# X's transposes in two halves around the last product of each block, and the bias table's transfers on another queue

### What is the reference?

```python
x = x + gate * (merged @ w_out); x = rms_norm(x, g_final)          # first block
x = x + even_mixer(rms_norm_2(x, g), ...)                          # second block
x = x + swiglu(rms_norm_2(x, g), w_gate, w_up, w_down)
x = x + odd_mixer(rms_norm_2(x, g), w_qkv, ..., rel_table, w_out)
x = x + moe_swiglu(rms_norm_2(x, g), w_router, ...)
x = x + fox_mixer(rmsnorm(x, g), ...)                              # third block
x = x + nsa_mixer(rmsnorm(x, g), ...)
return rmsnorm(x, final_g)
```

### What was edited?

At six seams, the transposes of the first two pairs of X's column tiles are issued ahead of the last of the four parts of the closing product, and those of the other two pairs ahead of the third k-tile of the next product (at the router, ahead of its fifth). The rows that are merged in the first block get the same, with the spreading of the gate rows between two parts. ScalarE's and VectorE's work on the transposes is cut in the same two halves; one split of a weight on VectorE moves from behind the first addition to behind the last one; at the first seam it moves ahead of two multiplications, and two upper halves move ahead of the second square on ScalarE. The four transfers of the bias table are begun by SyncE ahead of a weight chunk instead of by ScalarE.

```diff
+        def early_tiles(pe, seam, T):
+            return {3: lambda: T.pe(pe, halves_ready(pe, seam), 0, 2)}
+        def late_tiles(pe, seam, T):
+            pe.wait_ge(x_half, 4 * seam + 3)
+            return lambda: T.pe(pe, halves_ready(pe, seam), 2)
         def norm_act(act, seam, T):
+            T.act(act, 0, 2)
             act.wait_ge(x_half, 4 * seam + 3)
             square(act, 0, X)
-            T.act(act)
+            T.act(act, 2)
             act.wait_ge(x_half, 4 * seam + 4)
             square(act, 1, X)
...
-        def add_to_x(dve, seam, last_part, before=lambda: None, beside=lambda: None):
+        def add_to_x(dve, seam, last_part, T, before=lambda: None, beside=lambda: None):
             before()
             for i, (half, tt) in enumerate(PARTS):
                 if i < 3:
                     dve.wait_ge(out_ps, 3 * seam + i + 1)
                 else:
+                    if T:
+                        T.dve(dve, 0, 2)
                     last_part()
                 xs = X[:, tt, half * 512:half * 512 + 512]
                 nc.vector.tensor_tensor(xs, bank[2 * tt + half][:, :], xs, ALU.add).then_inc(x_half, 1)
-                if i == 0:
-                    beside()
+            beside()
+            if T:
+                T.dve(dve, 2)
...
     Project.pe(..., late=None):
+                        if late and c == 0 and tt == 0 and k0 + k == 2:
+                            late()
     OutProduct.pe(..., between={}, late=None):
+                    if late and n == self.chunks[1][0]:
+                        late()
...
+                        if closing and k == 0 and PARTS.index((half, tt)) in between:
+                            between[PARTS.index((half, tt))]()
...
 SyncE, ahead of the load of chunk c_in2[2][1]:
+                    TM1.wait(sp)
+                    for j in range(2):
+                        for b in range(2):
+                            sp.dma_start(P[:, j, 3072:5120]..., t["rel"]...).then_inc(rel_in, 16)
...
 ScalarE, first seam:
             TM1.act(act)
-            TM1.wait(act)
-            for j in range(2):
-                for b in range(2):
-                    act.dma_start(P[:, j, 3072:5120]..., t["rel"]...).then_inc(rel_in, 16)
             OUT1.splits(act)
-            T2.act(act)
-            for tt in range(TT):
-                square(act, tt, X)
+            T2.act(act, 0, 2)
+            act.wait_ge(x_half, 3)
+            square(act, 0, X)
+            T2.act(act, 2)
+            split_until(act, c_in2[0][0][0] + SPLIT + 1)
+            act.wait_ge(x_half, 4)
+            square(act, 1, X)
...
 VectorE, first seam:
                 else:
+                    T2.dve(dve, 0, 2)
                     OUT1.wait(dve)
...
-            T2.dve(dve)
+            OUT1.splits(dve)
+            T2.dve(dve, 2)
             dve.wait_ge(gfin_in, 16)
             dve.wait_ge(x_half, 4)
             for tt in range(TT):
                 nc.vector.tensor_tensor(O[:, tt, :], X[:, tt, :], GAIN, ALU.mult).then_inc(y_half, 1)
-            OUT1.splits(dve)
...
 TensorE, one seam of six:
-            OUT2[1].pe(pe, first=False, closes=True)
-            T3.pe(pe, halves_ready(pe, 1))
+            OUT2[1].pe(pe, first=False, closes=True, between=early_tiles(pe, 1, T3))
+            late3 = late_tiles(pe, 1, T3)
...
 TensorE, router:
             for kt in range(KD):
+                if kt == 4:
+                    late5()
                 T5.wait_tiles(pe, kt + 1)
...
 TensorE, first block:
-            AUP1.pe(pe, closes=True)
-            pe.wait_ge(up_used, 4)
-            (two gate rows spread over the partitions)
-            TM1.pe(pe, lambda i: pe.wait_ge(merged, 2 if i < 2 else 4))
+            AUP1.pe(pe, closes=True, between={1: gate_rows_spread, 3: lambda: TM1.pe(pe, merged_ready, 0, 2)})
             pe.wait_ge(gate_set, 2)
-            OUT1.pe(pe, operand=TM1, closes=True)
-            T2.pe(pe, halves_ready(pe, 0))
+            OUT1.pe(pe, operand=TM1, closes=True, between=early_tiles(pe, 0, T2), late=lambda: TM1.pe(pe, merged_ready, 2))
```

More of the change, by code:

```diff
@@ L350, in __init__, with pe @@
                 base["turn_dve"] += self.nd
-            def pe(self, pe, ready=lambda i: None):
-                for i in range(self.n):
+            def pe(self, pe, ready=lambda i: None, first=0, end=None):
+                for i in range(first, self.n if end is None else end):
                     ready(i)
@@ L363, in pe, with act @@
                     last.then_inc(turn_ready, 1)
-            def act(self, act):
-                for i in range(0, self.n, 1 if self.split else 2):
+            def act(self, act, first=0, end=None):
+                for i in range(first, self.n if end is None else end, 1 if self.split else 2):
                     act.wait_ge(turn_ready, self.b + i + 1)
@@ L371, in act, with dve @@
                     last.then_inc(turn_act, 1)
-            def dve(self, dve):
-                for i in range(0 if self.split else 1, self.n, 1 if self.split else 2):
+            def dve(self, dve, first=0, end=None):
+                for i in range(first if self.split else 1, self.n if end is None else end, 1 if self.split else 2):
                     if self.split:
@@ L471, in __init__, with pe @@
                 base["proj_act"] += len(jobs)
-            def pe(self, pe, operand, beside={}, by_parts=0):
+            def pe(self, pe, operand, beside={}, late=None, by_parts=0):
                 steps = [(c, part) for part in range(2) for c in range(by_parts)]
@@ L530, in __init__, with pe @@
                 self.outs, self.part_ps = outs or (lambda half, tt: bank[2 * tt + half]), part_ps or out_ps
-            def pe(self, pe, first=True, last_=True, operand=None, closes=False):
+            def pe(self, pe, first=True, last_=True, operand=None, closes=False, between={}, late=None):
                 total = self.chunks[-1][1] + self.chunks[-1][2]
                 for n, k0, nk in self.chunks:
+                    if late and n == self.chunks[1][0]:
+                        late()
                     if operand:
@@ L1138, in halves_ready @@
             return ready
+        def early_tiles(pe, seam, T):
[3 more added lines that the diff above has]
+            return lambda: T.pe(pe, halves_ready(pe, seam), 2)
         def norm_act(act, seam, T):
+            T.act(act, 0, 2)
             act.wait_ge(x_half, 4 * seam + 3)
             square(act, 0, X)
-            T.act(act)
+            T.act(act, 2)
             act.wait_ge(x_half, 4 * seam + 4)
             square(act, 1, X)
-        def norm(dve, T):
-            T.dve(dve)
-            rms(dve)
-        def add_to_x(dve, seam, last_part, before=lambda: None, beside=lambda: None):
+        def add_to_x(dve, seam, last_part, T, before=lambda: None, beside=lambda: None):
             before()
@@ L1161, in add_to_x, with add_product @@
                 nc.vector.tensor_tensor(xs, bank[2 * tt + half][:, :], xs, ALU.add).then_inc(x_half, 1)
-                if i == 0:
-                    beside()
-        def add_product(dve, seam, stage):
-            add_to_x(dve, seam, lambda: stage.wait(dve), lambda: stage.early_splits(dve), lambda: stage.splits(dve))
+            beside()
+            if T:
+                T.dve(dve, 2)
+        def add_product(dve, seam, stage, T=None):
+            add_to_x(dve, seam, lambda: stage.wait(dve), T, lambda: stage.early_splits(dve), lambda: stage.splits(dve))
         def rope(dve, view, cos, sin, heads, tiles):
@@ L1275, in scatter_last @@
             for half, tt in PARTS:
+                if (half, tt) == PARTS[-1]:
+                    T6.pe(pe, halves_ready(pe, seam), 0, 2)
                 last = nc.tensor.matmul(bank[2 * tt + half][:, :], MCOMB[:, tt * 128:tt * 128 + 128],
@@ L1306, in _ @@
             for n in range(N0):
+                if n == c_in2[2][1][0]:
+                    TM1.wait(sp)
+                    for j in range(2):
+                        for b in range(2):
+                            sp.dma_start(P[:, j, 3072:5120].rearrange("p (h b n) -> p h b n", h=8, b=2)[:, :, b, :],
+                                         t["rel"][:, 8 * j:8 * j + 8, 128 * (1 - b):128 * (1 - b) + 128]).then_inc(rel_in, 16)
                 if n == 1:
@@ L1543, in _ @@
             TM1.act(act)
-            TM1.wait(act)
-            for j in range(2):
-                for b in range(2):
-                    act.dma_start(P[:, j, 3072:5120].rearrange("p (h b n) -> p h b n", h=8, b=2)[:, :, b, :],
-                                  t["rel"][:, 8 * j:8 * j + 8, 128 * (1 - b):128 * (1 - b) + 128]).then_inc(rel_in, 16)
-            OUT1.splits(act)
-            T2.act(act)
-            for tt in range(TT):
-                square(act, tt, X)
+            OUT1.splits(act)
+            T2.act(act, 0, 2)
[5 more added lines that the diff above has]
+            square(act, 1, X)
             for tt in range(TT):
@@ L1853, in _ @@
```

(64 more changed lines are left out.)

### What does the profiler show before the change?

One profiled execution on the slowest core, in us unless ns is written; L12 is line 12 of the kernel. 1 busy time (PEld: TensorE's weight loads), 2 busy tenths in 40 slices (PEclk: granted clock), 3 DMA queues, 4 the chain that ended last, 5 costly groups with the idle time before them and its releaser, 6 DMA issues.

```text
span 2085.2 us, 26006 instructions
## 1 busy us (share of the span) xinstructions
PE 1977.7 (95%) x9573; PEld 1642.7 (79%) x9573; DVE 1534.7 (74%) x1734; ACT 1270.8 (61%) x1373; POOL 92.5 (4%) x98
## 2 busy tenths in 40 slices
PE   4998997999999899999999999999999999999997
PEld 3887786788888788888888888888887877878886
DVE  7656675544467688889898888989897874567675
ACT  3444564443355477878777777877777764555453
POOL 0000300000000140000000000000001000000000
PEclk9999998999999999999999999999999999999999
DMA  9763553455542299999999999999999975424400
GB/s 356 255 222 111 186 180 122 162 192 184 189 162 101 81 358 396 372 374 365 395 362 374 378 378 383 372 383 354 391 369 352 405 255 188 156 81 148 141 1 31
DMA packets 186125, 535.14 MB, mean 257 GB/s; under 512 B 12465, under 2 KB 23749, under 8 KB 186054
## 3 DMA queue, kind: packets, MB, share of 16 engines
q1 hardware_dynamic: 175648, 516.85, 67.7%
q10 hardware_dynamic: 8582, 11.02, 1.5%
q0 software_dynamic: 1824, 6.31, 1.1%
HBM read 521.02 MB, written 13.12 MB: 256 GB/s over the span
## 4 chain that ended last, share of the span: by engine, by line
PE 84%; DVE 8%; ACT 5%; issue 1%; DMA 1%; ACTq 0%; DVEq 0%; SPq 0%
PE bank L460 25%; PE bank L462 24%; PE bank L461 24%; DVE WL L1072 3%; PE bank L585 3%; ACT WH L1068 2%; PE bank L597 1%; PE bank L2503 1%; DMA ring<-in_od_we_up 1%; DVE P L1056 1%; PE bank L611 1%; PE bank L609 1%; PE bank L607 1%; PE bank L422 1%; DVE XTL L382 1%
## 5 line engine op out<-in xcount | busy, mean ns | idle before, releaser
L1072 DVE TENSOR_TENSOR WL<-ring,WH 128x2048 fp32r<-128x2048 f32 x475 | 1073.3, 2280 | 316.5 <-ACT WH L1068 313.0
L1068 ACT ACTIVATE WH<-ring 128x2048 fp32r<-128x2048 f32 x475 | 902.8, 1912 | 404.8 <-PE bank L462 369.9
L460 PE MATMUL bank<-WH,XTH 128*128 128x512 f32 (+3 forms) x1904 | 750.8, 394 | 34.5 <-DVE XTL L382 11.5
L462 PE MATMUL bank<-WH,XTL 128*128 128x512 f32 (+3 forms) x1904 | 740.9, 389 | 0.0
L461 PE MATMUL bank<-WL,XTH 128*128 128x512 f32 (+3 forms) x1904 | 740.6, 389 | 0.0
L460 PEld LDWEIGHTS bank<-WH,XTH 128*128 128x128 f32 x1904 | 362.7, 191 | 121.2 <-DVE WL L1072 29.8
L462 PEld LDWEIGHTS bank<-WH,XTL 128*128 128x128 f32 x1904 | 362.1, 190 | 74.5
L461 PEld LDWEIGHTS bank<-WL,XTH 128*128 128x128 f32 x1904 | 362.7, 191 | 69.9
L460 PE MATMUL bank<-WH,HTH 128*128 128x512 f32 (+1 forms) x568 | 219.8, 387 | 1.8 <-DVE HTL L1962 1.5
L462 PE MATMUL bank<-WH,HTL 128*128 128x512 f32 (+1 forms) x568 | 217.9, 384 | 0.0
L461 PE MATMUL bank<-WL,HTH 128*128 128x512 f32 (+1 forms) x568 | 217.6, 383 | 0.0
(11 more groups left out here) (418 smaller groups left out, 1407.9 us busy)
## 6 DMA issues: line engine op xcount, KB each, us to landing
ring<-in_od_we_gate SPq DMA_DIRECT2D x112, 1024.0 KB, 7.2
ring<-in_od_we_up SPq DMA_DIRECT2D x112, 1024.0 KB, 8.3
ring<-in_od_we_down SPq DMA_DIRECT2D x112, 1024.0 KB, 8.2
ring<-in_w_in SPq DMA_DIRECT2D x20, 1024.0 KB, 5.8
ring<-in_fox_w_in SPq DMA_DIRECT2D x16, 1024.0 KB, 5.4
ring<-in_nsa_w_in SPq DMA_DIRECT2D x14, 1024.0 KB, 5.0
ring<-in_w_ada SPq DMA_DIRECT2D x12, 1024.0 KB, 10.1
ring<-in_ev_w_in SPq DMA_DIRECT2D x12, 1024.0 KB, 5.2
```

What stands on the lines that cost most here:

```text
L460: nc.tensor.matmul(out, x[0], wt[0][:, k, :], start=start, stop=False, skip_group_check=check)
L462: return nc.tensor.matmul(out, x[1], wt[0][:, k, :], start=False, stop=stop, skip_group_check=check)
L1068: nc.scalar.activation(wh, slot_ap(n, nk, width), ACT.Copy).then_inc(hi_made, 1)
L1072: nc.vector.tensor_tensor(wl, slot_ap(n, nk, width), wh.bitcast(F32), ALU.subtract).then_inc(lo_made, 1)
```

### What were the times without the change?

| What | Value |
|---|---|
| time, median of 3 runs | 2091.34 us (2089.59 to 2092.48) |
| the profiled execution's own time | 2086.93 us |
| its span | 2085.2 us |
| TensorE matmuls busy | 1977.7 us (95%) |
| VectorE busy | 1534.7 us (74%) |
| ScalarE busy | 1270.8 us (61%) |
| chain that ended last, by engine | PE 84%, DVE 8%, ACT 5%, issue 1%, DMA 1% |
| split of a weight on VectorE, line 1072, mean | 2280 ns |
| split of a weight on ScalarE, line 1068, mean | 1912 ns |

### Did it help?

Run time stayed within half a per cent, down by 0.23%.

The changed kernel takes 2084.43 us in the median of 20 executions, the kernel before 2089.7 us beside it. The ratio is 0.9977, with a 95% interval of 0.9970 to 0.9983: faster by 4.8 us (3.6 to 6.3 us). The profiled execution took 2083.13 us, its span is 2081.3 us at a granted clock of 0.984.

A forecast was written before the change was run, and what follows sets the result against it. The prediction took TensorE as the bound (busy 95% of the span), so only idle gaps at seams could come back: 3.6 - 0.6 - 0.75 = 2.25 us saved, 2091.3 to 2089.0 us, range 2084.0 to 2093.0 us.

The forecast's parts named there:

- The gaps at the wide seams: Four seams followed by a wide product: TensorE's gaps sum to about 4.4 us, of which 3.6 us are saved.
- the 0.2 us taken off for switching: At each of the four seams followed by a wide product: an estimated 0.2 us lost to the extra switching.
- the fourth, behind the experts: Seam before a wide product: TensorE's gap there counted among four that sum to about 4.4 us, less 0.2 us for switching.
- The router, 0.6 us slower by the prediction: Router's seam: shorter product can't cover the second half, and a weight's low half (2.28 us) stands ahead; 0.6 us slower.
- The first seam, 0.75 us slower by the prediction: First seam: upper halves (3.72 us) precede three squares; low halves begin about 246.2, not 245.40 us; 0.75 us lost.
- The sum: Whole kernel: 3.6 - 0.6 - 0.75 = 2.25 us saved, 2091.3 to 2089.0 us, 0.11%.
- a change within 0.2%: Whole kernel: time within 0.2% of the kernel before, chance 0.55.
- the less likely case: Whole kernel: faster by over 0.2%, chance 0.34.
- the stated range: Whole kernel: time between 2084.0 and 2093.0 us.
- The way to the slow side: Other seams: next weights' halves, behind the second square on ScalarE, come late by 1 to 2 us each; 2096 us.

### Why was the prediction right in direction and its sum too small?

The main cause: the new order at three seams, with half of X's transposes before the last quarter of the closing product and half inside the next one, takes TensorE's wait for the first low half of X transposed (1.13 to 1.18 us each) off the path. With the change at these three seams alone the kernel took 2084.63 us, 0.9978 of the kernel before, as the whole change did (2084.43 us, 0.9977). No run separates the parts of that order: at these seams the change also lets ScalarE copy the first half ahead of its square of X. At the first of them, in the kernel before, the copies began 1.35 us after the transposes, right behind that square; in the changed kernel they began 0.63 us after them. So an estimated 0.7 us of the 1.18 us might come from ScalarE's order without any halves.

- **The gaps at the wide seams.** The prediction took four seams with about 4.4 us of gaps and left 3.6 us. At three of them it holds, with the 0.2 us taken off for switching at each, for which no row was given: gaps of 1.18, 1.13 and 1.13 us, 3.4 us together, gave 2.8 us. The stretches over them took 104.91, 101.06 and 83.77 us in the kernel before, and 103.80, 100.19 and 81.31 us after. The third also holds a time at the lower clock in the trace before (0.89 in the mean over 16 us, nothing in the trace after); the same old order without it, in the kernel that changes the first block alone, took 82.16 us. So the three are worth 1.11, 0.87 and 0.85 us, 2.8 us together. At the fourth, behind the experts, the step failed: it gives nothing. That closing product is only eight matmuls, and on VectorE a split of a weight of 2.29 us still stands ahead of the additions, so the early transposes wait 1.00 us for X and the next product 0.63 us for the first low half. From its first matmul to the forget sums the stretch takes 48.73 us in the new order and 48.77 us in the old one (in the kernel with the first block's part alone, at a like clock: 0.79 in both from 1712 to 1728 us). Two other traces with the new order had a clock of 0.68 there and took 50.8 us.

- **The router, 0.6 us slower by the prediction.** The prediction gave two reasons, that the shorter product can't cover the second half and that a weight's low half stands ahead of it on VectorE; both are in the trace, as a wait of 1.84 us in place of one of 1.18 us, and the size was right where it was looked for: with the router alone put back, the logits are turned 0.71 us earlier. The step that failed is that this would last: it came back in the next 5 us, in small matmuls that ran mostly at the lower clock in all five traces with the old order (0.57 us a pair) and at the upper one in all three with the new (0.37 us). The matmuls that gather the experts' rows begin within 0.1 us of the same time, and the kernel with the router put back took 2084.78 us.

- **The first seam, 0.75 us slower by the prediction.** The mechanism came as forecast: the low half stands behind the sum of the squares, and a wait of 3.23 us takes the place of three. It cost nothing instead of 0.75 us, as the low half began at 245.26 and not at 246.2 us. The prediction doesn't say when it took this chain to start; in the trace it runs with next to no gap, from the second half's copies at 235.79 us over the two upper halves and the three squares to the sum at 244.11 us, so the chain's end was put 0.94 us too late; at which step stays open. Moving the upper halves back doesn't help either: with them behind the squares the wait is 3.46 us, for then they stand behind ScalarE's load of a function table (1.28 us). The Trainium skill, in "PSUM — Partial Sum Buffer", section "Engine vs sequencer instructions", says that the queues of ScalarE and VectorE are strictly first in, first out. The trace agrees: VectorE had nothing to do for 3.51 us ahead of the squares' sum, while the upper halves for its next job had both been ready since 240.97 us.

- **The sum.** 2.25 us (0.11%) were forecast, from 2091.3 to 2089.0 us, with a change within 0.2% as the likeliest; it was 0.23%, so the less likely case came, and the time of 2084.43 us lies near the lower end of the stated range. Of the 4.6 us between forecast and time, 1.6 us are the start: the kernel before had 2091.34 us in three executions and 2089.7 us in 20. The terms as measured give 2.8 us at three seams and about 0 elsewhere, so against the 2.25 us the sum was short by the terms for the router and the first seam (1.35 us of costs that didn't last), and long by the 0.76 us that it took from the fourth seam. The runs show 4.8 us. Part of the rest is the clock. Within one kernel the time goes with the mean granted clock of an execution, by 0.54 to 0.75 us for each 0.001 in seven of the eight kernels (0.37 in the one with the upper halves behind the squares); the 20 executions of the changed kernel had 0.9803, those of the kernel before 0.9790 (35 beside one set of runs) and 0.9793 (23 beside another). With the mean times brought to 0.980 at 0.7 us for each 0.001, an estimate, the kernel before took 2088.1 and 2089.0 us, the changed one 2085.3 us, that with three seams 2085.1 us: 2.8 to 3.7 us of gain, and 0.7 to 0.9 us that is the clock's. That makes 3.7 to 4.3 us between these means; the 4.8 us are a ratio of medians. That the granted clock is higher because the gaps are gone isn't shown: with the gaps filled by idle transposes the kernel took 0.9999 of the time before at a mean of 0.9792. Those fillers are transposes, so a gap filled with other matmuls wasn't tried.

- **The way to the slow side**, that at other seams the next weights' halves come late by 1 to 2 us each and the kernel takes 2096 us, came only as far as the lateness. At the first later seam the next two low halves do begin late, at 393.91 us against 392.18 us in the kernel before, in a trace that ran 0.16 us ahead there. But TensorE has no wait behind them: its next one is the 1.5 us for the first feed-forward chunk's transposes, the same as before.

The Trainium skill, in "Perfetto Trace Analysis", section "Optimization Strategies", says that where the matmul engine idles for others, the engines that block the critical path are what to work on. Here the blocking engine was VectorE, and it was not made faster: it is busy 1534.6 us against 1534.7 us, and the gain is in the order of the work alone.

What stays open is why the first block's part, alone, took 1.0017 of the time before. Its trace has no loss in the first block, but times at the lower clock in code that it doesn't touch (0.83 against 1.00 from 1604 to 1624 us). The kernel with three seams alone has 0.83 there too and took 2084.63 us, and with the mean times brought to a clock of 0.980 as above the first block's part alone takes an estimated 2090.8 us against 2088.1 us, so the clock isn't shown to be the cause. Together with the later seams the first block's part costs nothing that runs can tell.

### What carries over to other kernels?

A dependent step between two products (finish, add, transpose, split, start) can be cut in halves that run under the end of one product and the start of the next; the gain is the wait of the busiest engine at that place, about 1 us for each seam here (0.85 to 1.11 us), and it needs products long enough on both sides. Where the closing product is short, or another job stands first in the helping engine's queue, the wait only moved here. Before cutting, look whether a job that nobody waits for stands ahead of the step, as ScalarE's square did: putting it behind is a smaller step, and no run here shows how much of the gain it would give alone. Steps of 0.04% each are read from the same stretch in several traces at a like clock, since executions of one kernel differ by more.

### What did the runs show of the hardware?

Executions of one kernel differ by up to 11 us (2084.08 to 2094.84 us in 20 of the kernel before), and a good part of it goes with the mean granted clock, 0.976 to 0.984 in the runs of the changed kernel (2089.4 us at 0.976, 2083.2 us at 0.984). In the traces the clock falls to the lower of its two levels, 1.2 GHz, mostly behind places where TensorE waited for some 1.5 to 5 us; near 1720 us, though, all eight traces have such a time in the middle of a product. It doesn't fall at the same places each time: the kernel before had such a time from 1840 to 1856 us (0.89 in the mean), none of the seven other kernels here had it there. The stretch around it, in the same code and order, took 83.77 us with it and 82.16 us without: 1.6 us for one such time, nearly twice the 0.85 us that this seam gained. At the first seam it fell behind the wait of 3.46 us in the one kernel that has this wait (0.92 from 232 to 250 us), and not behind the 3.23 us of the changed kernel (1.00).
